# A two-layer encoder with a routed mixture of experts: constant bf16 products on TensorE in its waits, a shorter router, and the gated product in two halves

## The chip, the cores and the metric

The kernel runs on one core of a Trainium2 chip, written by hand for five engines that run their own instruction streams and meet only at semaphores: TensorE (PE), VectorE (DVE), ScalarE (ACT), GpSimd (POOL) and SyncE (SP), which here only issues DMAs. The metric is the device time of one execution in microseconds (us), as the median of several runs.

## What is computed

The input is 512 tokens by 1024 features, in float32. Layer 0 mixes tokens by grouped attention and by a convolution, layer 1 by differential attention. What matters here is what stands behind each mixer, the mixture of experts:

```python
def _hier_moe(h, w_group, b_group, w_expert, b_expert, w1, w3, w2):
    pg = softmax(xt @ w_group + b_group)            # 4 groups
    g_val, g_idx = lax.top_k(pg, 1)
    el = (xt @ w_expert + b_expert).reshape(N, 4, 8)
    pe = softmax(el[arange(N), g_idx])              # 8 experts of the group
    e_val, e_idx = lax.top_k(pe, 2)
    gate = g_val[:, None] * e_val / sum(e_val)
    ...
    def expert_block(args):
        xblk, e = args
        return (silu(xblk @ w1[e]) * (xblk @ w3[e])) @ w2[e]
    ...
```

Each layer has 32 experts of 1024 by 512 (w1 and w3) and 512 by 1024 (w2), 6.3 MB each in float32. Every token goes to two of them.

## The kernel before

**Experts.** The tokens of an expert are put into blocks of 32 slots (some 47 blocks a layer). One pass of the block loop, for block b, runs on PE in this order: the up product of w1 and w3 (64 matmuls, L855, into bank 1), the sums of the block before into the tokens (`token_sums` 0 and 1, L824), a half of the next block's row transposes (L815), two transposes of the gated product `hh` (L869), the other half of the row transposes, the down product with w2 (32 matmuls, L876), and `token_sums` 2 and 3. Beside it ACT takes Silu of half of bank 1 (L1141), DVE multiplies it with the other half into `hh` (L1550), ACT copies the transposed `hh` to `hT` (L1143) and scales the result (L1148); DVE adds the sums to X, four additions of 128x512 at a time (`add_sums`, L1543, twice a block). `token_sums` 2 waits for the first two and the last two additions of the first `add_sums`.

**Weights.** SP loads an expert as three pieces of 2 MB into a ring of 10 pieces. A piece is loaded when the expert whose place it takes has finished its up product (semaphore `s_g1`) or its down product (`s_g2`), and so the ring holds a little over three experts. Most of the first ten pieces of a layer are loaded during the output projection and the router; one waits for the normalised rows to be stored in DRAM (`s_hnst`), piece (3, 0) for the router's last table (`s_gate`), piece (3, 1) for the up product of expert 0.

**Router.** After the output projection PE computes the logits (L573) and signals `s_lgps`. DVE then works through a chain of some 60 small instructions, each waiting for the one before (`link`): logits, largest group, two largest experts, one-hot rows `OH` and their sum `Mb`; PE ranks the tokens of each expert with it (L788) and counts them (L792); DVE makes block counts, PE their running sum (L795); DVE makes `slotsel` and `blksel`, and from them PE makes a table of the token of every slot (64 matmuls, L800), DVE the gather indices `idxI` (L1505). POOL gathers the first rows by them (`gather`, L1644 and L1647), ACT copies them (L1138) and PE transposes them (L815), DVE scales them to `xT` (L1536), and the up product of block 0 can start. Before that row transpose PE has in its queue a second table, with the gate weights (64 matmuls, L806), for which DVE works out the weights (L1509 to L1524) from exponentials that ACT takes (L1126, L1128). ACT takes them after it has normalised three rows of X (POOL does the fourth, L1631), stored them, and waited for the stores (`s_hnst`, L1122).

**Between the layers.** `add_sums` ends the expert stage, ACT squares rows, POOL and DVE normalise them into HN, DVE splits the first weights of the next projection (L368, for `wlo`), PE transposes HN (L597) for ACT and DVE, which make `hi` and `lo` of it, and the dense products (L403) start.

Of the kernel before, what the change touches and what calls it, by code (L numbers as in the profile page):

```python
# [11 lines left out]
P = 128  # L12
T, D = 512, 1024
TT, KD = T // P, D // P
DEPTH = 2
# [6 lines left out]
NG, NPG, NE = 4, 8, 32  # L22
FH = 512
# [26 lines left out]
for _n, _w in (("nmix", 2 * KD), ("nffn", 2 * KD), ("nffr", 2 * KD), ("qn", HD), ("kn", HD), ("convw", 4 * CONV_W), ("convb", 4),  # L50
               ("gng", 4), ("gnb", 4), ("subln", 1), ("lam", 4 * HD), ("relb", 8),
               ("wr", 2 * KD * (NG + NE)), ("br", 2 * (NG + NE))):
    P_COLS[_n] = (_at, _w)
    _at += _w
# [3 lines left out]
def build(nc, x, consts, params, bucket, norm_final, ev_w_in, ev_w_out, od_w_in, od_w_out, w1, w3, w2, out):  # L58
# [9 lines left out]
    with ctx:  # L68
# [22 lines left out]
        keep_size = (16 * KB + 4 * (C_W + P_W) + 3 * KB + 127) // 128 * 128  # L91
# [93 lines left out]
        tl = Region(tail_at, tail_size)  # L185
        slotsel = tl.take("slotsel", [P, 8, SLOT])
        blksel = tl.take("blksel", [P, 8, NBLK + 4])
        blkt = tl.take("blkt", [P, 8, NBLK + 4])
        blkv = tl.take("blkv", [P, 8, NBLK + 4])
# [16 lines left out]
        lg = sm.take("lg", [P, TT, NG + NE])  # L206
        g8 = sm.take("g8", [P, TT, 8])
# [9 lines left out]
        lohi = sm.take("lohi", [P, TT, 2])  # L217
        flip = sm.take("flip", [P, 4, TT])
# [13 lines left out]
        blkf = keep2.take("blkf", [P, NE + 1])  # L232
# [5 lines left out]
        B = [BB[:, i, :] for i in range(8)]  # L238

# [25 lines left out]
        s_gmean, s_gcen, s_gsq, s_gvar, s_grs, s_gnr, s_gy = (sem(n) for n in ("s_gmean", "s_gcen", "s_gsq", "s_gvar", "s_grs", "s_gnr", "s_gy"))  # L265
# [20 lines left out]
        def sems2(name):  # L286
# [3 lines left out]
        s_hnst, s_lgps, s_rt, s_gexp, s_rank, s_cnt, s_nb, s_bst, s_sel, s_idx, s_tabs = (  # L290
            sem(n) for n in ("s_hnst", "s_lgps", "s_rt", "s_gexp", "s_rank", "s_cnt", "s_nb", "s_bst",
# [18 lines left out]
        s_tgc, s_vsel, s_vidx, s_gate = sems2("s_tgc"), sem("s_vsel"), sem("s_vidx"), sem("s_gate")  # L310
# [13 lines left out]
        HN_BASE = (0, TT, 2 * TT - 1, 3 * TT - 1, 4 * TT - 2)  # L324
# [107 lines left out]
        def _(sp):  # L432
# [34 lines left out]
            for l in range(DEPTH):  # L467
# [55 lines left out]
                sp.wait_ge(s_bst, 2 * l + 2)  # L523
# [32 lines left out]
        def _(pe):  # L556
            ident = cst("ident")
            pe.wait_ge(s_ct, 16)

            def rows_to_features(l, half, t):  # L560
# [7 lines left out]
            def logits(l, half, t):  # L568
# [3 lines left out]
                for k in range(4 * half, 4 * half + 4):  # L572
                    last = pe.matmul(norm_bank(l, 0, t)[:, 0:NG + NE], hTf[:, k, t * P:t * P + P], w[:, l, k, :],  # L573
                                     start=k == 0, stop=k == KD - 1)
# [26 lines left out]
            def mixer0():  # L601
# [44 lines left out]
                for c in range(4):  # L646
                    pe.wait_ge(s_cev, c + 1)
                    pe.matmul(B[c][:, :], cst("blk64"), sg0[:, c, :], start=True, stop=True).then_inc(s_gmean, 1)
# [16 lines left out]
                for c in range(4):  # L665
                    pe.wait_ge(s_gsq, c + 1)
                    pe.matmul(B[c][:, :], cst("blk64"), P0[:, c // 2, c % 2, :], start=True, stop=True).then_inc(s_gvar, 1)
# [35 lines left out]
            def mixer1():  # L703
                transposes(2)
# [72 lines left out]
            def router(l):  # L777
# [5 lines left out]

                pe.wait_ge(s_rt, 3 * l + 3)
                pe.wait_ge(s_cbf, 3)
# [4 lines left out]
                last.then_inc(s_rank, 1)  # L790
# [4 lines left out]
                pe.matmul(B[4][:, 0:NE + 1], nbb[:, :], cbf[0:NE, 2, 0:NE + 1], start=True, stop=True).then_inc(s_cnt, 1)  # L795

                pe.wait_ge(s_sel, l + 1)
                for j in range(8):
                    for q in range(NQ):
                        last = pe.matmul(B[5][q * SLOT:q * SLOT + SLOT, 0:NBLK + 4], slotsel[:, j, :], blkt[:, j, :], start=j == 0, stop=j == 7)  # L800
                last.then_inc(s_idx, 1)

                pe.wait_ge(s_vsel, l + 1)
                for j in range(8):
                    for q in range(NQ):
                        last = pe.matmul(B[6][q * SLOT:q * SLOT + SLOT, 0:NBLK + 4], slotsel[:, j, :], blkv[:, j, :], start=j == 0, stop=j == 7)  # L806
                last.then_inc(s_vidx, 1)

            def experts(l):
# [24 lines left out]
                def expert(e, b0, b1, i=0, ahead=True):  # L834
# [9 lines left out]
                    with pe.Fori(b0, b1) as b:  # L844
# [19 lines left out]
                        pe.wait_ge(s_xcp[l], b + 4)  # L864
                        row_transposes((0,))
                        pe.wait_ge(s_tabs, l + 1)
                        pe.wait_ge(s_h[l], b + 1)
                        for a in range(2):
                            last = pe.transpose(B[2][:, 2 * a * SLOT:2 * (a + 1) * SLOT], hh[:, a * P:a * P + P], ident[0:2 * SLOT, 0:2 * SLOT])  # L869
                        last.then_inc(s_htr[l], 1)  # L870
                        row_transposes((1,)).then_inc(s_xtr[l], 1)
                        wait_piece(2)
                        pe.wait_ge(s_hT[l], b + 1)
                        for k in range(FK):
                            for q in range(NQ):
                                last = pe.matmul(B[3][q * SLOT:q * SLOT + SLOT, 0:DQ], hT[:, k, :], WD[slot_of(e, 2)][:, k, q * DQ:q * DQ + DQ],  # L876
                                                 start=k == 0, stop=k == FK - 1)
# [4 lines left out]

                pe.wait_ge(s_xcp[l], 3)
# [7 lines left out]
                for e in range(rest, NE):  # L891
                    bounds = expert(e, *bounds, 0, e < NE - 1)
# [19 lines left out]
        def _(act):  # L912
# [47 lines left out]
            def mixer0():  # L960
# [47 lines left out]
                for c in range(4):  # L1008
                    act.wait_ge(s_gvar, c + 1)
# [94 lines left out]
            def router(l):  # L1104
                for t in range(TT):
                    squares(l, 1, t)
                act.wait_ge(s_rstd, 2 * l + 1)
                act.wait_ge(s_lgps, l + 1)
                def store_rows(t):
                    if t < TT - 1:  # L1110
                        act.wait_ge(s_hn, HN_BASE[2 * l + 1] + t + 1)
                    else:
# [682 lines left out]
```

## Time and profile before

| | |
|---|---|
| median of 3 runs (lowest to highest) | 1543.44 us (1541.41 to 1545.32) |
| the profiled execution: its own time / the span of its instructions | 1543.24 us / 1541.4 us |
| busy: PE / PE weight loads / DVE / ACT / POOL | 85% / 55% / 59% / 35% / 26% of the span |
| granted TensorE clock, mean | 0.932 of full speed |
| DMA | 455.65 MB, a mean of 296 GB/s |

Times within the trace are counted from the start of the span. The execution's own time is 1.8 us longer than its span. Shares of busy time are means over stages that have different limits: a stage's limit is read from that stage alone.

### The profile page before, as it was taken

To read this page: it belongs to the slowest core of one execution; us is meant where nothing else is said; L and a number is where in the kernel's file an instruction comes from. 1 tells how busy PE (TensorE), PEld (TensorE's weight loads), DVE (VectorE), ACT (ScalarE), POOL (GpSimd) and SP (SyncE) were. 2 spreads that over 40 slices of the span, in tenths; PEclk is the share of its full clock that TensorE was granted. 3 is DMA by queue.
4 is the path that set the end of the run, shared out by engine and by line. 5 is a ranking of instruction groups with operands and counts; after the bars stand their busy time and mean duration, and the time that the engine had idled before them with its cause. 6 is when DMAs were issued, how large, how long until landed. Compare 5 with 4: busy or idle time off the path is not lost.

```text
span 1541.4 us, 40500 instructions
## 1 busy us (share of the span) xinstructions
PE 1310.4 (85%) x16222; PEld 854.8 (55%) x16223; DVE 904.5 (59%) x1746; ACT 543.1 (35%) x1026; POOL 403.1 (26%) x552
## 2 busy tenths in 40 slices
PE   7998995977777879996999999959989799977673
PEld 5875684544444545553888545845555455544342
DVE  5475636655555557775433576365776577655445
ACT  4516743322222223333322587222333233322222
POOL 4022302322223233332000133013333233323222
PEclk9999997988899999997999999978999899998897
DMA  4313047999999999995332210878599999999994
GB/s 174 111 57 144 1 192 282 390 425 430 427 428 427 427 428 427 429 426 241 106 109 83 77 37 13 327 273 354 227 424 431 425 391 375 427 426 427 427 427 170
DMA packets 60464, 455.65 MB, mean 296 GB/s; under 512 B 6340, under 2 KB 7936, under 8 KB 27056
## 3 DMA queue, kind: packets, MB, share of 16 engines
q1 hardware_dynamic: 53712, 439.01, 69.3%
q0 software_dynamic: 4896, 8.41, 1.5%
q10 hardware_dynamic: 1728, 6.29, 1.0%
q8 instruction: 108, 1.77, 0.4%
q14 instruction: 20, 0.16, 0.0%
HBM read 452.34 MB, written 6.32 MB: 298 GB/s over the span
## 4 chain that ended last, share of the span: by engine, by line
PE 66%; DMA 21%; DVE 5%; issue 4%; ACT 3%; SPq 1%; POOL 0%; DVEq 0%; POOLq 0%; ACTq 0%
PE bank L403 19%; PE bank L855 19%; DMA wu<-in_w 15%; PE bank L876 8%; PE bank L824 6%; DMA wd<-in_w 4%; PE bank L718 2%; PE bank L730 2%; PE bank L629 2%; PE bank L869 1%; ACT hT L1143 1%; PE bank L815 1%; PE bank L760 1%; PE bank L573 1%; PE bank L683 1%
## 5 line engine op out<-in xcount | busy, mean ns | idle before, releaser
L855 PE MATMUL bank<-wu,xT 128*32 128x256 f32 x6080 | 393.0, 415 | 111.3 <-DMA wu<-in_w 74.1
L1543 DVE TENSOR_TENSOR X<-bank,X 128x512 f32<-128x512 f32 x776 | 480.5, 681 | 5.8 <-PE bank L824 2.8
L855 PEld LDWEIGHTS bank<-wu,xT 128*32 128x32 f32 x6080 | 207.0, 119 | 267.8 <-issue 164.5
L1660 POOL TENSOR_SCALAR Sm<-CT,tgc 128x512 fp32r<-128x512 f32 x96 | 151.0, 1573 | 566.1 <-PE bank L824 566.1
L876 PE MATMUL bank<-wd,hT 128*32 128x256 f32 x3040 | 185.7, 384 | 21.3 <-ACT hT L1143 18.6
L1550 DVE TENSOR_TENSOR hh<-bank,sgate 64x256 f32<-64x256 f32 x95 | 40.4, 426 | 220.8 <-ACT sgate L1141 220.8
L368 DVE TENSOR_TENSOR wlo<-raw,whi 128x512 fp32r<-128x512 f32 (+1 forms) x112 | 76.2, 692 | 131.4 <-ACT whi L360 131.3
L876 PEld LDWEIGHTS bank<-wd,hT 128*32 128x32 f32 x3040 | 107.3, 110 | 71.8 <-issue 35.0
L1148 ACT ACTIVATE yhi<-bank,tgc 128x256 fp32r<-128x256 f32 x95 | 45.0, 473 | 275.7 <-PE bank L824 275.7
L1141 ACT ACTIVATE sgate<-bank 64x256 f32<-64x256 f32 x95 | 35.8, 376 | 289.8 <-PE bank L855 289.8
L1647 POOL DMA_INDIRECT xg<-hn_dram,icol x102 | 112.1, 1099 | 77.8 <-POOL icol L1644 77.8
L824 PE MATMUL bank<-yhi,Sm 32*128 32x256 f32 x1552 | 123.1, 331 | 7.6 <-DMA xg<-hn_dram,icol 5.0
L824 PEld LDWEIGHTS bank<-yhi,Sm 32*128 32x128 f32 x1552 | 75.9, 185 | 87.1 <-DVE X L1543 66.5
L1141 ACT ACT_TABLE_LOAD x95 | 121.9, 1283 | 1.6
L360 ACT ACTIVATE whi<-raw 128x512 fp32r<-128x512 f32 (+1 forms) x112 | 67.8, 615 | 152.1 <-PE bank L403 142.6
L1557 DVE SCALAR_TENSOR_TENSOR ylo<-bank,tgc,yhi 128x256 fp32r<-128x256 f32 x95 | 46.0, 484 | 126.4 <-ACT yhi L1148 126.4
L824 PE MATMUL bank<-ylo,Sm 32*128 32x256 f32 x1552 | 102.8, 278 | 0.0
L403 PE MATMUL bank<-whi,hi 128*128 128x512 f32 x224 | 89.6, 400 | 1.4 <-DVE lo L1194 1.4
L403 PE MATMUL bank<-whi,lo 128*128 128x512 f32 x224 | 87.4, 390 | 0.0
L403 PE MATMUL bank<-wlo,hi 128*128 128x512 f32 x224 | 87.3, 390 | 0.0
L403 PE MATMUL bank<-hi,whi 128*128 128x512 f32 x208 | 81.1, 390 | 0.9 <-DVE lo L1194 0.9
L403 PE MATMUL bank<-hi,wlo 128*128 128x512 f32 x208 | 81.0, 389 | 0.0
(228 smaller groups left out, 1675.2 us busy)
## 6 DMA issues: line engine op xcount, KB each, us to landing
wu<-in_w SPq DMA_DIRECT2D x124, 2048.0 KB, 29.4
wd<-in_w SPq DMA_DIRECT2D x64, 2048.0 KB, 28.4
raw<-in_od_w_in SPq DMA_DIRECT2D x12, 1024.0 KB, 5.1
wu<-in_w SPq DMA_DIRECT2D x8, 1024.0 KB, 29.3
raw<-in_ev_w_in SPq DMA_DIRECT2D x6, 1024.0 KB, 5.1
raw<-in_ev_w_out SPq DMA_DIRECT2D x4, 1024.0 KB, 7.9
hn_dram<-HN ACTq DMA_DIRECT2D x8, 512.0 KB, 5.8
raw<-in_od_w_out SPq DMA_DIRECT2D x4, 1024.0 KB, 10.0
```

The source lines that it names most:

```text
L360: act.activation(chunked(whi[:, u % 4, 0:w], G, False), chunked(raw[:, c % 2, k % 4, 0:w], G, True), ACT.Copy).then_inc(s_uhi, 1)
L368: dve.tensor_tensor(chunked(wlo[:, u % 4, 0:w], G, False), chunked(raw[:, c % 2, k % 4, 0:w], G, True), chunked(whi[:, u % 4, 0:w].bitcast ...
L403: last = pe.matmul(b, lhsT, rhs, start=(k == 0 and n == 0), stop=(k == KD - 1 and n == 2))
L824: last = pe.matmul(B[bank + q][:, t % 2 * DQ:t % 2 * DQ + DQ], Sm[q * SLOT:q * SLOT + SLOT, t * P:t * P + P], part[q * SLOT:q * SLOT + SLO ...
L855: last = pe.matmul(B[1][q * SLOT:q * SLOT + SLOT, 0:HH], xT[:, k, :], WU[slot_of(e, q // 2)][:, k, q % 2 * HH:q % 2 * HH + HH], start=k == ...
L876: last = pe.matmul(B[3][q * SLOT:q * SLOT + SLOT, 0:DQ], hT[:, k, :], WD[slot_of(e, 2)][:, k, q * DQ:q * DQ + DQ], start=k == 0, stop=k == ...
L1141: act.activation(sgate[2 * SLOT:P, :], B[1][0:2 * SLOT, 0:HH], ACT.Silu).then_inc(s_sg[l], 1)
L1148: act.activation(yhi[:, :], B[3][:, 0:DQ], ACT.Copy, scale=tgc[:, 1:2]).then_inc(s_yev[l], 1)
L1543: dve.tensor_tensor(xq, B[bank + q][:, :].rearrange("p (t c) -> p t c", t=2), xq, ALU.add).then_inc(signal, 1)
L1557: dve.scalar_tensor_tensor(out=ylo[:, :], in0=B[3][:, 0:DQ], scalar=tgc[:, 1:2], in1=yhi[:, :].bitcast(F32), op0=ALU.mult, op1=ALU.subtrac ...
L1647: pool.indirect_dma_start(out=xg[:, odd, :], out_offset=None, in_=hn_dram[l].rearrange("t (q c) -> (t q) c", q=NQ), in_offset=bass.Indirec ...
L1660: pool.tensor_scalar(Sm[:, :], iotaT, tgc[:, 0:1], None, ALU.is_equal).then_inc(s_sel1[l], 1)
```

## The change

Six edits. (1) `keep_running(bank, n)` puts n bf16 products of constants (128x128 by 128x256, into a bank that nobody reads then) into PE's stream: 30 behind the logits, 18 before the table of slots, 30 behind the table of weights, 18 before the last expert, and 30 at the start of layer 1's mixer. (2) The logits get four empty columns, so that the group's maximum is read from them directly; scaling and bias become one instruction for each 128 tokens, and several instructions of the router that went over halves or tiles become one; the ranks are compared with the thresholds while PE sums the block counts, and those counts take two instructions instead of five; the smaller-and-larger ordering of the two experts goes; the tables are made from `slott` and `slotv` (32 wide) instead of `blkt` and `blkv` (68 wide). (3) The normalised rows are all ACT's, two of them in a buffer of their own (`HNA`), so that ACT starts when the row scales are there and not when the logits are. (4) The first two gathers take their indices from `idxI` without a copy. (5) Silu, gated product, its transposes and `hT` go in two halves, columns of even and of odd place, and the down product takes the k of the first half first. (6) Some semaphores are merged.

```diff
+            def keep_running(bank, n):
+                for _ in range(n):
+                    pe.matmul(bank[:, 0:2 * P], cbf[:, 1, :], cbf[:, 0:2, :].rearrange("p j c -> p (j c)"), start=True, stop=True)
...
             def mixer1():
+                pe.wait_ge(s_mo[0], NQ)
+                keep_running(B[1], 30)
                 transposes(2)
...
                 last.then_inc(s_lgps, 1)
+                pe.wait_ge(s_cbf, 3)
+                keep_running(B[(1, 7)[l]], 30)
                 pe.wait_ge(s_rt, 3 * l + 3)
...
                 pe.matmul(B[4][:, 0:NE + 1], nbb[:, :], cbf[0:NE, 2, 0:NE + 1], start=True, stop=True).then_inc(s_cnt, 1)
-                pe.wait_ge(s_sel, l + 1)
+                keep_running(B[(1, 7)[l]], 18)
+                pe.wait_ge(s_sel, 2 * l + 1)
...
+                        for a in range(2):
+                            pe.wait_ge(*((s_tabs, l + 1), (s_ct, 16))[a])
+                            pe.wait_ge((s_h, s_h2)[a][l], b + 1)
+                            pe.transpose(hh_t[a], hh[:, a * P:a * P + P], ident[0:2 * SLOT, 0:2 * SLOT]).then_inc(s_htr[l], 1)
+                            if a == 0:
+                                pe.wait_ge(s_xcp[l], b + 4)
+                            last = row_transposes((a,))
+                        last.then_inc(s_xtr[l], 1)
                         wait_piece(2)
+                        for a in range(2):
+                            pe.wait_ge((s_hT, s_hT2)[a][l], b + 1)
+                            for c in range(2):
+                                k = 2 * c + a
...
+                keep_running(B[2], 30)
                 pe.wait_ge(s_xcp[l], 3)
                 row_transposes((0, 1)).then_inc(s_xtr[l], 1)
...
+                    if e == NE - 1:
+                        keep_running(B[2], 18)
                     bounds = expert(e, *bounds, 0, e < NE - 1)
...
+                act.wait_ge(s_rsq, 2 * TT * (l + 1))
+                act.wait_ge(s_rstd, l + 1)
+                for t in range(TT):
+                    if t == 2:
+                        act.wait_ge(s_lgps, l + 1)
+                    act.activation(norm_rows(t).rearrange("q (k p) -> q k p", k=KD), X[:, t, :].rearrange("q (p k) -> q k p", k=KD),
                                    ACT.Copy, scale=stats[:, 8 + t:9 + t]).then_inc(s_hn, 1)
...
+                    for a in range(2):
+                        act.activation(sgate[2 * SLOT:P, a * P:a * P + P], B[1][0:2 * SLOT, 0:HH].rearrange("q (p a) -> q a p", a=2)[:, a, :], ACT.Silu
+                                       ).then_inc(s_sg[l], 1)
...
-                link(dve.tensor_tensor(lg[:, :, :], lgp, bcast(stats[:, 8:12], NG + NE), ALU.mult))
-                link(dve.tensor_tensor(lg[:, :, :], lg[:, :, :], br, ALU.add))
-                link(dve.tensor_copy(g8[:, :, 0:NG], lg[:, :, 0:NG]))
                 for t in range(TT):
+                    (link if t == TT - 1 else count)(dve.scalar_tensor_tensor(out=lg[:, t, :], in0=B[first + t][:, 0:NL], scalar=stats[:, 8 + t:9 + t],
+                                                                              in1=br, op0=ALU.mult, op1=ALU.add))
...
+                link(dve.tensor_scalar(nbk[:, 1:1 + NTHR], cst("thr")[0:NE, :], B[3][0:NE, 0:1], 1.0, ALU.is_lt, ALU.add,
+                                       accum_out=nbk[:, NTHR + 2:NTHR + 3]))
...
-                pool.tensor_scalar(HN[:, TT - 1, :].rearrange("q (k p) -> q k p", k=KD), X[:, TT - 1, :].rearrange("q (p k) -> q k p", k=KD),
-                                   stats[:, 8 + TT - 1:8 + TT], None, ALU.mult).then_inc(s_rstd, 1)
...
-                gather(0, 0)
-                gather(1, 1)
+                for b in range(2):
+                    pool.wait_ge(s_xcp[l], b + 1)
+                    rows_of(idxI[:, b:b + 1], b)
```

## Rows read from the trace of the kernel before

**Rows 1.** Two stretches: us, PE busy (x), granted clock, DMA share, GB/s.

```profile
272.00:700.00 428.00, 357.15 (x5704) 0.92 1.01 425
1098.00:1115.00 17.00, 16.40 (x284) 1.00 0.04 14
```

**Rows 2.** The timeline of SP's DMA issues in layer 1: start, us, engine, line.

```profile
1115.16 0.33 SPq L447 DMA_DIRECT2D wu<-in_w  x1
...
1274.74 0.33 SPq L447 DMA_DIRECT2D wu<-in_w  x1
```

**Rows 3.** The chain that ended last, in order of time: start, us, what.

```profile
270.66 5.85 PE bank L855 x64
...
715.65 3.50 PE bank L876 x32
...
732.44 2.40 DVE wlo L368 x4
...
735.65 122.64 PE bank L403 x540
...
1044.75 6.21 PE bank L855 x64
...
1212.42 6.01 PE bank L855 x64
```

**Rows 4.** The timeline of layer 0's router: start, us, engine, line, [idle before, releaser].

```profile
246.32 1.98 DVE L1443 TENSOR_TENSOR lg<-lg,PR 128x144 f32<-128x144 f32 x1
...
254.07 0.45 PE L788 MATMUL bank<-Mb,cbf 128*128 128x32 bf16 x10 [8.13 <-DVE Mb L1474]
...
260.92 2.04 PE L800 MATMUL bank<-blkt,slotsel 128*32 128x68 f32 x64 [4.17 <-DVE blkt L1503]
...
266.26 2.04 PE L806 MATMUL bank<-blkv,slotsel 128*32 128x68 f32 x64 [3.30 <-DVE blkv L1524]
...
268.30 0.66 PE L815 MATMUL bank<-CT,xs 128*128 128x128 f32 x2
```

**Rows 5.** Groups of DVE's instructions in that router: busy us, mean ns of one.

```profile
L1503 DVE TENSOR_TENSOR blkt<-blksel,CT 128x544 f32<-128x544 f32 x1 | 0.7, 725 | 0.0
...
L1456 DVE TENSOR_TENSOR elw<-lg,ohg 128x32 f32<-128x32 f32 x4 | 0.5, 187 | 0.0
```

**Rows 6.** The timeline of ACT in layer 0's router.

```profile
259.87 0.42 ACT L1123 ACTIVATE yhi<-CT 128x256 fp32r<-128x256 f32 x1 [7.65 <-DMA hn_dram<-HN]
...
260.61 1.28 ACT L1126 ACT_TABLE_LOAD   x1
```

**Rows 7.** The stores to `hn_dram`: the time from issue to landing.

```profile
DMA to landing us min/median/max: 4.8/5.8/7.1
```

**Rows 8.** Stretches of layer 0's router and first block, columns as in rows 1.

```profile
246.00:247.80 1.80, 0.00 (x0) 1.00 1.06 451
248.00:270.60 22.60, 5.60 (x145) 0.50 0.78 274
270.70:275.00 4.30, 4.30 (x44) 0.50 0.91 385
```

**Rows 9.** The timeline of layer 1's router, the table of weights.

```profile
1040.61 2.04 PE L806 MATMUL bank<-blkv,slotsel 128*32 128x68 f32 x64 [3.33 <-DVE blkv L1524]
```

**Rows 10.** The timeline of one block in layer 1, from its up product on.

```profile
1238.91 3.66 PE L855 MATMUL bank<-wu,xT 128*32 128x256 f32 x64
...
1242.63 0.38 ACT L1141 ACTIVATE sgate<-bank 64x256 f32<-64x256 f32 x1 [1.38 <-PE bank L855]
...
1243.50 2.48 DVE L1543 TENSOR_TENSOR X<-bank,X 128x512 f32<-128x512 f32 x4
...
1244.38 1.93 PE L876 MATMUL bank<-wd,hT 128*32 128x256 f32 x32 [0.20 <-ACT hT L1143]
```

**Rows 11.** ACT reading rows of 1024 straight (L919) and at a stride (L1116).

```profile
L919 ACT ACTIVATE HN<-X 128x1024 f32<-128x1024 f32 x12 | 12.6, 1051 | 17.1 <-DVE X L1543 13.2 <-DMA X<-in_x 3.7
...
L1116 ACT ACTIVATE HN<-X,stats 128x1024 f32<-128x1024 f32 x6 | 12.4, 2123 | 8.6 <-PE bank L573 8.6
```

More of the change, by code:

```diff
@@ L22 @@
 NG, NPG, NE = 4, 8, 32
+NGP = 8
+NL = NGP + NE
 FH = 512
@@ L185, in build @@
         tl = Region(tail_at, tail_size)
+        HNA = tl.take("HNA", [P, 2, D])
+        tl = Region(rows_at, 8 * KB)
         slotsel = tl.take("slotsel", [P, 8, SLOT])
+        slott = tl.take("slott", [P, 8, SLOT])
+        slotv = tl.take("slotv", [P, 8, SLOT])
         blksel = tl.take("blksel", [P, 8, NBLK + 4])
-        blkt = tl.take("blkt", [P, 8, NBLK + 4])
-        blkv = tl.take("blkv", [P, 8, NBLK + 4])
         thrm = tl.take("thrm", [P, 8, NTHR])
@@ L205, in build @@
         sm.take("spare", [P, T])
-        lg = sm.take("lg", [P, TT, NG + NE])
-        g8 = sm.take("g8", [P, TT, 8])
+        lg = sm.take("lg", [P, TT, NL])
+        gd = sm.take("gd", [P, TT, NG])
         gm = sm.take("gm", [P, TT, 8])
@@ L647, in mixer0 @@
                     pe.wait_ge(s_cev, c + 1)
-                    pe.matmul(B[c][:, :], cst("blk64"), sg0[:, c, :], start=True, stop=True).then_inc(s_gmean, 1)
+                    pe.matmul(B[c][:, :], cst("blk64"), sg0[:, c, :], start=True, stop=True).then_inc(s_gmom, 1)
                 N = A_HEADS // 2 * TT
@@ L666, in mixer0 @@
                     pe.wait_ge(s_gsq, c + 1)
-                    pe.matmul(B[c][:, :], cst("blk64"), P0[:, c // 2, c % 2, :], start=True, stop=True).then_inc(s_gvar, 1)
+                    pe.matmul(B[c][:, :], cst("blk64"), P0[:, c // 2, c % 2, :], start=True, stop=True).then_inc(s_gmom, 1)
                 pe.wait_ge(s_qT, 4)
@@ L1474, in router @@
                 dve.tensor_tensor(Mb[:, :, :], OH[:, :, 0, :], OH[:, :, 1, :], ALU.add).then_inc(s_rt, 1)
-                dve.wait_ge(s_rank, l + 1)
+                dve.wait_ge(s_cnt, 3 * l + 1)
                 rp = B[2][:, 0:TT * NE].rearrange("p (t e) -> p t e", t=TT)
-                for j in range(2):
-                    (link if j else count)(dve.tensor_tensor(pk[:, :, j, :], OH[:, :, j, :], rp, ALU.mult))
+                link(dve.tensor_tensor(pk[:, :, :, :], OH[:, :, :, :], rp.unsqueeze(2).broadcast_to([P, TT, 2, NE]), ALU.mult))
@@ L1770, in pack_params @@
     put("relb", d["rel_bias"], 32)
-    wr = np.concatenate([d["moe_w_group"], d["moe_w_expert"]], axis=2)
-    put("wr", wr.reshape(2, KD, P, NG + NE).transpose(2, 0, 1, 3).reshape(P, -1))
-    put("br", np.concatenate([d["moe_b_group"], d["moe_b_expert"]], axis=1).reshape(1, -1))
+    wr = np.concatenate([d["moe_w_group"], np.zeros((2, D, NGP - NG), np.float32), d["moe_w_expert"]], axis=2)
+    put("wr", wr.reshape(2, KD, P, NL).transpose(2, 0, 1, 3).reshape(P, -1))
+    put("br", np.concatenate([d["moe_b_group"], np.full((2, NGP - NG), -3.0e38, np.float32), d["moe_b_expert"]], axis=1).reshape(1, -1))
     return pr
```

183 lines of the change are left out of this document (77 added, 106 removed).

## The prediction, made before the change was run

> **What bounds the kernel now.** I read the slices of the page first, for where DMA is full, then windows over the expert stages, SP's timeline where DMA stops, the chain that ended last, and the timelines of the two routers, of one block and of the step between the layers.
>
> In layer 0's experts DMA is full from 272 to 700 us, at 425 GB/s, while PE is busy 357 of 428 us [rows 1]. Work saved on PE there is worth nothing: the stage ends a fixed time after its stream of weights starts, and that start is SP's load of piece (3, 1), let go by the up product of block 0 (5.85 us from 270.66, done at 276.5 [rows 3]). What makes that product end earlier moves the whole layer.
>
> Layer 1 is different. From 1098 to 1115 DMA moves 14 GB/s while PE is 96% busy [rows 1]: the ring is full and the blocks are the limit. DMA goes on at 1115.16, and after a second stop at 1274.74 [rows 2], each time when an up product ends. From block 0's up product (1044.75 plus 6.21, done at 1050.96) to 1115.1 there are 8 block periods of 8.02 us; from the up product that starts at 1212.42, when its weights have landed, to 1274.7 there are 7 more [rows 3]. So layer 1 gains what block 0 gains, and 15 times what a block gains. Behind 1276 DMA is full again, as in rows 1.
>
> **The DVE chain of the router.** The logits' bias (1.98 us beside POOL's row [rows 4]), the scaling and a copy become four short instructions, which I estimate at 0.5 together: 2.0 saved. Eight small products and sums of 0.19 us become two of about 0.3 [rows 5], the ordering of the experts goes, one-hot rows go in one: another 0.8. So `Mb` is there 2.8 us sooner and L788 starts at 251.2 instead of 254.07 [rows 4]. The block counts lose three linked steps (0.5), the comparison with thresholds hides behind PE's running sum (0.6), and `slott` takes the place of `blkt` (0.73 us [rows 5], for about 0.4): with small change 1.5. PE can start the first table (L800) at 256.6 instead of 260.92, 4.3 sooner. What the table costs depends on the clock (2.04 us at the low level [rows 4], perhaps 1.1 at the high one), and the 18 products ahead of it could hold it back by 0.6. I take the table finished 4 us sooner: at 259.0 in layer 0, 1033 in layer 1. The first gather then saves its copy too, some 0.6.
>
> **What is late next: the table of weights.** The row transposes for block 0 stand behind L806 in PE's queue. In layer 0 L806 ends at 268.30 and the transposes start at 268.30 [rows 4], so that table is already as late as the gather. Behind the first table DVE has 7 linked steps and a 32-wide product instead of 10 and a 68-wide one, 1.2 us less. In layer 1 L806 would start at 1034.9 instead of 1040.61 [rows 9]. In layer 0 DVE must wait for ACT's exponentials: ACT waits for the row stores until 259.87, clears two tiles and loads a table for 1.28 us [rows 6]. Its longest landing, 7.1 us [rows 7], puts the last store's issue at about 252.8. ACT's four rows begin some 2 us sooner than its three did and end at about the same time, so the last store goes out at 252.3, but the others two us earlier; I take the shorter landings, 4.8 to 5.8 us [rows 7]: 257.1 to 258.1, so exponentials at about 260 and L806 at 261.8. At 2.04 us each, the tables of weights end at 263.85 and 1036.95.
>
> **The 30 products ahead of the row transposes.** These come in PE's order between L806 and the transposes, and so whatever they take counts. The dense stream runs 540 matmuls of 512 columns in 122.64 us at the high clock [rows 3], 0.227 each; 256 columns are then about 0.114, and twice that, less a little, 0.215 at the low level. So 30 take 3.4 to 6.5 us. The clock at that point: in layer 0 it was still full at 247.8, PE having done nothing since 246.0, then at 0.50 (the level of 1.2 GHz) through all the small products of the router, the two tables included, and it rose only at 275, some 4.5 us into block 0's up product [rows 8]. The new products leave PE idle for about 1.9 us before L788 and 2 to 3 us before L806, so I expect the low level there. If the rise comes as long after L806's start as it came after the up product's, 2.5 us of the 30 pass at the low level (12 products) and 18 at the high one (2.1): 4.6 us. The transposes then start at 268.4 in layer 0 (0.1 late) and 1041.5 in layer 1 (1.1 sooner): nearly all that the router saved is spent here. Without the products the transposes would follow the table of weights at once.
>
> In return block 0's up product runs at the high level, 3.66 [rows 10] for 5.85 and 6.21: 2.2 and 2.55 sooner. **Layer 0: 2.1; layer 1: 3.6.** Everything behind block 0 in layer 0 rests on DMA, which has room: only two pieces, 10 us of it, lie between the row stores and 276.5.
>
> **A block.** From the up product's end at 1242.57 to the down product at 1244.38 [rows 10] PE waits on Silu, product, transposes and copy. With halves the first chain starts the down product about 0.36 sooner if half a Silu takes 0.27 (an estimate: the whole takes 0.38 for 256 columns [rows 10], and not all of that can be halved), and the second half arrives before it is wanted. But DVE's two products end a little later than one, `add_sums` (2.48 us) ends 3.46 to 3.65 after the up product, and `token_sums` 2 waits for its last two additions: that leaves 0.22 a block. With a half Silu at the whole one's 0.38 [rows 10] 0.05 is left. The bounds are 0 and 0.36; I take 0.15, between the two worked cases. **15 periods: 2.25.**
>
> ACT would read every second column of bank 1. The only strided read of ACT in the trace is in SBUF: 1024 elements in 2123 ns for 1051 straight [rows 11]; no run here shows one in PSUM. The Trainium skill, "Advanced Engine Details and Errata", section PSUM Cachelines, says that two consecutive float32 share a line and should be contiguous for best throughput; by that rule the halves would cost 0.38 each, and this edit would be worth 0.75 us instead of 2.25.
>
> **The small terms.** Between the layers DVE splits weights until 734.84 (732.44 plus 2.40) and the dense products start at 735.65 [rows 3], so faster transposes gain at most 0.1; 30 products from 725.7 on, started at the low level, end near 731 and could cost 0.2 (2.3 if they stay low). The last expert's down product in layer 0 took 3.50 us [rows 3] for the usual 1.93 [rows 10]; 18 products a whole expert earlier change that only by luck: 0.2 saved. In layer 1 the same 18 stand before an up product that ran in two halves just ahead of the last weights: 0.2 lost. Sum 0.2 lost. The merged semaphores, four empty logits columns and ACT's fourth row (covered by DVE's chain, which ends after it; else up to 2 us on the stores) are put at nothing.
>
> **Sum:** 2.1 + 3.6 + 2.25 - 0.2 = 7.75 us less than the profiled execution's 1543.24: 1535.5. The median shown, 1543.44, is the same within 0.2.
>
> **Rivals.** *(a) The Silu halves cost what the whole cost*, as the sentence on PSUM lines would have it: for it ACT's strided row [rows 11], against it DVE's read of the same columns, at the pace of a straight one. 15 x 0.05 = 0.75: 1537.
> *(b) The clock stays up from the logits to the experts.* For it, 48 products fill half of PE's idle time in the router; against it, two gaps as long as that after which it fell. Then tables take 1.1 and the 30 products 3.4: block 0's up product ends 4.7 sooner in layer 0 and 6.8 in layer 1; with 2.25 for the blocks, 1529.5, and with the best block 1526.
> *(c) The change does not do what it says:* the 30 products run at the low level throughout (6.5 us), so that layer 0 gains 0.2, layer 1 1.85, the blocks 0.75, less 1 for the step between layers: 1541.5.
> *(d) Slower: products of constants do not lift the clock.* As in (c), and block 0's up product stays at 5.85 and 6.21: 2.0 late in layer 0, 0.7 in layer 1, 2.3 between the layers, the blocks gain nothing: 1548. It decides as soon as the 30 products last longer than about 4.5 us in layer 0 with no faster product behind them. For it: 5.6 us of PE work in the router left the clock at 0.50 [rows 8]; against it: those were small products with gaps, the new ones stand without a gap.
>
> **Numbers.** Forecast 0.36, (a) 0.20, (b) 0.22, (c) 0.15, (d) 0.07. A measurement of this kernel tells 0.3% (4.6 us) from no change. Faster by more than that: all of (b), 0.92 of the forecast, 0.8 of (a): 0.71. Within it: the rest of these and nearly all of (c): 0.21. Slower: (d) and a little of (c): 0.08. The range leaves out (d) and the edges: 1526 to 1542.
>
> **What the new profile would show.** Right: L800 at least 3.5 us sooner after the logits; the 30 products of `keep_running` ending after ACT's first copy of rows in both layers, the row transposes right behind them; block 0's up product at 3.7 us; periods of 7.8 to 7.95 us in layer 1's full-ring stretches; DMA full without a gap in layer 0 from block 0 on, and still two stops in layer 1. Wrong: products that are done before the rows are there, or a granted clock of 1.00 through the router (then (b)); an up product of block 0 still near 6 us (then (d)); a period of 7.7 or of 8.0 us; a DMA gap in layer 0, which would take the gain of its router away.

## The result

The changed kernel takes 1533.25 us (median of 7 runs, 1531.42 to 1537.78) beside 1544.22 of the kernel before (7 runs): a ratio of 0.9942, 95% interval 0.9930 to 0.9954, so 0.6% faster. Ratios and their intervals come from all the runs of both kernels, those before run alongside; they are not the quotient of the two medians, which is 0.9929 here. The forecast was 1535.5 in a range of 1526 to 1542. The profiled execution took 1531.85 us, with a span of 1529.8 (11.6 less) and a mean granted clock of 0.944 for 0.932.

Windows over both expert stages after the change, columns as in [rows 1], and SP's issues at the two points where layer 1's weights go on, as in [rows 2]:

```profile
270.00:697.00 427.00, 361.16 (x5720) 0.92 1.00 424
1088.00:1104.00 16.00, 15.75 (x276) 1.00 0.06 25
```

```profile
1104.80 0.33 SPq L450 DMA_DIRECT2D wu<-in_w  x1
...
1262.63 0.33 SPq L450 DMA_DIRECT2D wu<-in_w  x1
```

The limits stand where they stood: layer 0 is full of DMA from its first block on, layer 1 stops twice, and goes on 10.4 and 12.1 us sooner than before.

Layer 0's router, PE's timeline and then that of ACT, SP and POOL, for [rows 4] and [rows 6]:

```profile
255.84 1.49 PE L812 MATMUL bank<-blksel,slott 128*32 128x68 f32 x64
262.35 2.04 PE L818 MATMUL bank<-blksel,slotv 128*32 128x68 f32 x64 [5.01 <-DVE slotv L1528]
264.32 4.66 PE L566 MATMUL bank<-cbf 128*128 128x256 bf16 x30
268.82 0.38 PE L827 MATMUL bank<-CT,xs 128*128 128x128 f32 x2
269.72 3.66 PE L867 MATMUL bank<-wu,xT 128*32 128x256 f32 x64 [0.52 <-DVE xT L1540]
```

```profile
258.35 0.37 SPq L452 DMA_DIRECT2D wd<-in_w  x1
258.36 0.42 ACT L1142 ACTIVATE yhi<-CT 128x256 fp32r<-128x256 f32 x1 [7.35 <-DMA hn_dram<-HN]
259.23 1.27 POOL L1646 DMA_INDIRECT xg<-hn_dram,idxI  x1 [16.51 <-DMA hn_dram<-HN]
265.77 0.42 ACT L1157 ACTIVATE xs<-xg 128x256 f32<-128x256 f32 x1 [5.06 <-DMA xg<-hn_dram,idxI]
```

The same points in the kernel before:

```profile
259.86 0.37 SPq L449 DMA_DIRECT2D wd<-in_w  x1
264.55 1.26 POOL L1647 DMA_INDIRECT xg<-hn_dram,icol  x1 [0.88 <-POOL icol L1644]
267.74 0.42 ACT L1138 ACTIVATE xs<-xg 128x256 f32<-128x256 f32 x1 [5.53 <-DMA xg<-hn_dram,icol]
```

The gather was issued 4.3 us sooner after the logits (14.3 us for 18.6), as soon as the row stores had landed, but its rows were copied only 1.0 us sooner (21.2 for 22.2): from issue to copy it took 6.5 us for 3.2. It now leaves within a microsecond of a 2 MB weight piece that waits for the same stores, where before it came 4.7 us behind that piece's issue.

The 30 products (L566) last 4.66 us, and the transposes behind them start 2.6 us after ACT has copied the gathered rows (265.77 plus 0.42). The granted clock rises within them; two windows over their first and last part (columns as in [rows 1]):

```profile
264.40:266.70 2.30, 2.30 (x12) 0.50 1.18 354
267.20:268.70 1.50, 1.50 (x16) 1.00 0.91 371
```

The up product then starts 0.90 us after the transposes; before, with the same transposes in front, it was 2.36 (268.30 to 270.66, [rows 3, 4]). Layer 1's router, for [rows 9]:

```profile
1029.83 2.04 PE L818 MATMUL bank<-blksel,slotv 128*32 128x68 f32 x64 [2.94 <-DVE slotv L1528]
1031.80 4.92 PE L566 MATMUL bank<-cbf 128*128 128x256 bf16 x30
1036.55 0.38 PE L827 MATMUL bank<-CT,xs 128*128 128x128 f32 x2
1037.67 3.66 PE L867 MATMUL bank<-wu,xT 128*32 128x256 f32 x64 [0.74 <-DVE xT L1540]
```

Layer 0's last down product, the step to layer 1 and its first dense product, for [rows 3]:

```profile
711.96 1.93 PE L891 MATMUL bank<-wd,hT 128*32 128x256 f32 x32 [1.21 <-DMA wd<-in_w]
720.50 5.25 PE L566 MATMUL bank<-cbf 128*128 128x256 bf16 x30 [1.17 <-DVE X L1547]
...
730.39 0.47 PE L406 MATMUL bank<-hi,whi 128*128 128x512 f32 x1 [1.15 <-DVE lo L1216]
```

One block of layer 1, for [rows 10], and the group of all half Silus (its mean is 263 ns):

```profile
1045.56 3.66 PE L867 MATMUL bank<-wu,xT 128*32 128x256 f32 x64
1049.29 0.43 ACT L1161 ACTIVATE sgate<-bank 64x128 f32<-64x128 f32 x2 [1.36 <-PE bank L867]
1050.12 2.48 DVE L1547 TENSOR_TENSOR X<-bank,X 128x512 f32<-128x512 f32 x4
1050.92 1.93 PE L891 MATMUL bank<-wd,hT 128*32 128x256 f32 x32
1053.46 3.66 PE L867 MATMUL bank<-wu,xT 128*32 128x256 f32 x64
```

```profile
L1161 ACT ACTIVATE sgate<-bank 64x128 f32<-64x128 f32 x190 | 41.0, 263 | 293.1 <-PE bank L867 293.1
```

A period (one up product's start to the next) is 7.90 us for 8.02, and the down product starts 1.70 us after the up product's end (1.81 before).

Where the 11.6 us of the span came from, by differences between the two traces, in us:

| stretch | before | after | difference |
|---|---|---|---|
| start to end of layer 0's logits | 245.94 | 244.96 | -1.0 |
| logits to end of block 0's up product, layer 0 | 30.57 | 28.42 | -2.15 |
| from there to the start of layer 0's last down product | 439.14 | 438.58 | -0.6 |
| from there to layer 1's dense products | 20.00 | 18.43 | -1.57 |
| from there to the end of layer 1's logits | 284.61 | 284.54 | -0.1 |
| logits to end of block 0's up product, layer 1 | 30.70 | 26.40 | -4.3 |
| from there to layer 1's last down product | 463.80 | 461.76 | -2.0 |
| from there to the end | 26.6 | 26.7 | +0.1 |

### The profile page after: what moved, and what is told of

It reads as the page before. It is cut to its first block, busy times and chain, and to the rows that moved or that the text cites. A ratio compares the mean times of both kernels' runs of the same rounds, so it can differ in the third digit from the quotient of the medians.

```text
span 1529.8 us, 41656 instructions
## 1 busy us (share of the span) xinstructions
PE 1340.6 (88%) x16444; PEld 863.2 (56%) x16445; DVE 902.6 (59%) x1799; ACT 570.7 (37%) x1218; POOL 394.8 (26%) x550
## 4 chain that ended last, share of the span: by engine, by line
PE 68%; DMA 20%; issue 4%; DVE 3%; ACT 2%; POOL 1%; SPq 0%; DVEq 0%; ACTq 0%; POOLq 0%
PE bank L867 20%; PE bank L406 19%; DMA wu<-in_w 16%; PE bank L891 8%; PE bank L836 6%; PE bank L827 2%; DMA wd<-in_w 2%; PE bank L879 2%; PE bank L740 2%; PE bank L728 2%; PE bank L637 2%; PE bank L770 1%; DMA hn_dram<-HN 1%; DVE X L1547 1%; PE bank L566 1%
## 5 line engine op out<-in xcount | busy, mean ns | idle before, releaser
L867 PE MATMUL bank<-wu,xT 128*32 128x256 f32 x6080 | 388.9, 412 | 114.0 <-DMA wu<-in_w 78.6
L1555 DVE TENSOR_TENSOR hh<-bank,sgate 64x128 f32<-64x128 f32 x190 | 47.5, 289 | 213.3 <-ACT sgate L1161 213.3
L1161 ACT ACTIVATE sgate<-bank 64x128 f32<-64x128 f32 x190 | 41.0, 263 | 293.1 <-PE bank L867 293.1
L1646 POOL DMA_INDIRECT xg<-hn_dram,icol x98 | 108.6, 1108 | 74.7 <-POOL icol L1654 74.7
L891 PEld LDWEIGHTS bank<-wd,hT 128*32 128x32 f32 x3040 | 89.1, 109 | 61.8 <-DMA wd<-in_w 1.6
```

Of the source, the lines that this page charges most:

```text
L867: last = pe.matmul(B[1][q * SLOT:q * SLOT + SLOT, 0:HH], xT[:, k, :], WU[slot_of(e, q // 2)][:, k, q % 2 * HH:q % 2 * HH + HH], start=k == ...
L1161: act.activation(sgate[2 * SLOT:P, a * P:a * P + P], B[1][0:2 * SLOT, 0:HH].rearrange("q (p a) -> q a p", a=2)[:, a, :], ACT.Silu).then_in ...
L1555: dve.tensor_tensor(hh[:, a * P:a * P + P], B[1][2 * SLOT:P, 0:HH].rearrange("q (p a) -> q a p", a=2)[:, a, :], sgate[2 * SLOT:P, a * P:a ...
L1646: pool.indirect_dma_start(out=xg[:, odd, :], out_offset=None, in_=hn_dram[l].rearrange("t (q c) -> (t q) c", q=NQ), in_offset=bass.Indirec ...
```

## The experiments

The theory after this comparison: the products ahead of the row transposes work twice, by the clock and by the 1.5 us that went between transposes and up product. I put the latter down to PE's instruction stream: when the products still run after the rows are there, the stream gets past the transposes and through the set-up of the block loop meanwhile. The rivals: the router's shorter chain alone, the clock alone, or nothing but the products.

**Products and router apart.**

`e1_no_products`: all five `keep_running` calls gone from the changed kernel. 

> The changed kernel without any constant product. Theory A (the products give a little, all of it at three places): row transposes start when the gathered rows are copied, but PE's set-up stands again between them and block 0's up product and that product is back near 5.9 us, so that it ends about 1.0 us later than in the changed kernel in layer 0 and 2.4 in layer 1; the last down product of layer 0 is back at 3.5 us (1.6 later); between the layers 0.2 comes back. 1533.2 + 4.8 = 1538.0. Rival B (the products cost what they return, as the terms of the prediction have it for layer 0): 1533 to 1534.5. Rival C (nearly all of the gain is the products'): 1541 or more.

`e2_no_row_products`: only the 30 ahead of the row transposes gone.

```diff
-                keep_running(B[2], 30)
                 pe.wait_ge(s_xcp[l], 3)
                 row_transposes((0, 1)).then_inc(s_xtr[l], 1)
```

> The changed kernel without the 30 products ahead of the first row transposes; the other products stay. Theory A (while these products run, PE's own stream gets past the set-up of the block loop, which before took some 1.3 us between the transposes and the up product): transposes 2.5 us sooner in layer 0 and 1.3 in layer 1, but 2.3 to 2.4 us from their start to the up product instead of 0.9 to 1.1, and an up product of 5.8 to 6.2 us: its end 1.0 us later in layer 0, 2.4 in layer 1, so 1536.6. Rival B (the clock's gain alone, no set-up hidden): the distance from transposes to up product stays at about 1.0, its end 0.4 us sooner in layer 0 and 1.1 later in layer 1: 1534.0.

`e4_before_plus_products`: the same calls in the kernel before, nothing else. 

> The kernel before with the constant products alone, at the same six places in PE's order. Theory A: 30 products behind the table of weights, which is late here, put the transposes off by 4.6 to 4.9 us; 2.2 to 2.5 come back from the up product and 1.3 from the set-up, so that it ends 1.0 us later in layer 0 and 1.2 in layer 1; 1.6 come back at the last down product of layer 0; 0.2 are lost between the layers: 0.8 us slower than the kernel before, 1545.0. Rival C (the products carry the gain whatever the router does): 1539. Rival D (the clock does not rise with them): 1550.

Measured beside 1543.89 of the kernel before: 1538.60 without products (ratio 0.9961, 0.9948 to 0.9974), 1538.43 without the 30 (0.9956, 0.9940 to 0.9973), and 1540.52 for products alone (0.9983, 0.9973 to 0.9993). PE in layer 0 without products, and with products alone:

```profile
262.08 2.04 PE L814 MATMUL bank<-blksel,slotv 128*32 128x68 f32 x64 [4.65 <-DVE slotv L1521]
266.13 0.66 PE L823 MATMUL bank<-CT,xs 128*128 128x128 f32 x2 [2.01 <-ACT xs L1150]
268.51 5.91 PE L863 MATMUL bank<-wu,xT 128*32 128x256 f32 x64 [1.72 <-issue]
```

```profile
264.84 1.16 PE L815 MATMUL bank<-blkv,slotsel 128*32 128x68 f32 x64 [3.30 <-DVE blkv L1536]
265.93 5.09 PE L563 MATMUL bank<-cbf 128*128 128x256 bf16 x30
...
271.75 3.66 PE L864 MATMUL bank<-wu,xT 128*32 128x256 f32 x64 [0.52 <-DVE xT L1548]
```

Without products the transposes wait for the gathered rows, not for the table, and 1.72 us of "issue" (PE waits for nothing that the profile shows) and a slow up product follow. By the medians the 30 are worth 5.2 us (1538.43 against 1533.25) and the rest of the change 5.5; by the ratios, whose intervals overlap, the 30 are worth only 2 to 3. In the two traces the routers differ by 4.8 us (the sums below). How large the 30 products' share of the whole gain is, is not settled. The other products gain nothing without them (first against second kernel). Products alone gained where I expected a loss of 0.8: in layer 0 those ahead of the first table lifted the clock for both tables (1.15 and 1.16 us for 2.04 each), which I had left out; in layer 1 the second table stayed at 2.04.

**Where the products stand.**

`e5_products_ahead_of_table` and `e6_split_products`, in one cut:

```diff
+                keep_running(B[(1, 7)[l]], 30)
                 pe.wait_ge(s_sel, 2 * l + 2)
...
-                keep_running(B[2], 30)
+                keep_running(B[2], 22)
```

Both have the 30 ahead of the table of weights. Behind it the first has none, the second 22 (the last line is the second's alone).

> The changed kernel with its 30 products moved from behind the table of weights to ahead of it, where PE waits some 5 us for DVE's weights in layer 0 and 2.9 in layer 1; none stand between that table and the row transposes. Theory A (the products are worth two things: the clock, and the time for which PE's stream can get ahead behind transposes that already have their rows): the table takes 1.2 us instead of 2.0 and the transposes start with the rows, 2.2 us sooner in layer 0 and 1.3 in layer 1, but the set-up of 1.3 us stands again between them and the up product, and so the up product starts about 1.2 us sooner in layer 0 and no sooner in layer 1; if it runs at 3.7 us the kernel takes 1532, if the clock falls again in the 2 us before the rows are there and it runs at 5.9, 1536. Rival B (what counts is only that the products are out of the way): 1530.

> The changed kernel with 30 products ahead of the table of weights and 22 instead of 30 behind it. Theory A (the products ahead of the table lift the clock, those behind it last until the rows are there, and PE's set-up is hidden behind them): table 1.2 us, 22 products 2.5 us at the high clock, transposes at 266.2 instead of 268.8 in layer 0 and some 0.7 us sooner in layer 1, 0.9 us from them to an up product of 3.66 us: its end 1.9 us sooner in layer 0 and 0.7 in layer 1, 1530.6. Rival B (the clock is low there whatever stands ahead): table 2.0 and 22 products at 0.215, 4.7 us, nothing gained in layer 0, up to 2 us lost in layer 1, and an up product near 5 us: 1535 to 1537.

They took 1539.16 (0.9969, 0.9952 to 0.9986) and 1537.22 (0.9968, 0.9958 to 0.9978) beside 1542.80, where the changed kernel, run with them, took 1532.36 (0.9936, 0.9921 to 0.9951). The first is beyond theory A's slower case, the second at rival B's time, but not for its reason. Layer 0 of the first, layer 1 of the second:

```profile
262.63 1.16 PE L819 MATMUL bank<-blksel,slotv 128*32 128x68 f32 x64 [2.32 <-DVE slotv L1528]
266.61 0.66 PE L828 MATMUL bank<-CT,xs 128*128 128x128 f32 x2 [2.82 <-ACT xs L1157]
268.91 6.52 PE L868 MATMUL bank<-wu,xT 128*32 128x256 f32 x64 [1.65 <-issue]
```

```profile
1031.95 2.58 PE L566 MATMUL bank<-cbf 128*128 128x256 bf16 x22
1038.04 0.44 PE L828 MATMUL bank<-CT,xs 128*128 128x128 f32 x2 [3.51 <-ACT xs L1158]
1040.18 6.32 PE L868 MATMUL bank<-wu,xT 128*32 128x256 f32 x64 [1.70 <-issue]
```

The clock does rise early, as expected (the first's table takes 1.16 us, the second's 22 products 2.58), and is at the low level again (0.50 granted) when the up product starts: PE waits 2.8 and 3.5 us for the rows, and 1.65 and 1.70 us of "issue" follow the transposes. In layer 0 of the second, where the 22 ended after the rows were there, the up product took 3.66 us. So the theory needs one more clause: the products have to outlast the rows.

**How many.** `e9_outlast_rows` has (22, 55) by layer in place of the 22, `e10_sixty` 60 in place of the changed kernel's 30, `e11_eighteen_in_layer0` (18, 30).

> 30 products ahead of the table of weights in both layers, behind it 22 in layer 0 and 55 in layer 1. Theory A2 (what counts is that the products last until the gathered rows are there, anywhere from 20.2 to 22.6 us after the logits in layer 1's traces so far; products that end sooner leave PE idle, lose the clock and uncover the set-up): 55 take 6.3 us at the high clock and end near 1038.3, transposes at once, 0.9 us to an up product of 3.66 us: it ends 28 us after the logits instead of 31.5 with 22, and the kernel takes 3.5 us less than with 22: 1533.7. Rival B2 (products ahead of the table are harmful by themselves, or the length behind it does not matter): 1537.

> The changed kernel with 60 instead of 30 products behind the table of weights, in both layers. Theory A2: the rows are there before the 60 are done, so the second 30 stand on the path at the high clock, 0.114 us each: 3.4 us in layer 0 and 3.4 us in layer 1, less up to 1.5 in layer 1 when its rows are late: 1538 to 1540. Rival B2 (products there cost nothing, the path runs elsewhere): 1533.

> The changed kernel with 18 instead of 30 products behind the table of weights in layer 0; layer 1 as it is. Theory A2: in layer 0 the rows were there 2.2 to 2.6 us before the 30 products were done; 12 of them, at 0.114 us, are 1.37 too many; with 18 they still outlast the rows, the clock is up, and the up product ends 1.3 us sooner: 1531.6 where the changed kernel has 1532.9. Rival B2 (the clock has not risen by then or falls again, and the up product takes 5 us or more): 1533 to 1535.

Beside 1542.20 they took 1533.68 (0.9948, 0.9935 to 0.9961), 1540.59 (0.9996, 0.9985 to 1.0008) and 1532.76 (0.9947, 0.9934 to 0.9960). Layer 0 and layer 1 of the kernel with 22 and 55:

```profile
262.79 2.58 PE L566 MATMUL bank<-cbf 128*128 128x256 bf16 x22
265.55 0.44 PE L828 MATMUL bank<-CT,xs 128*128 128x128 f32 x2 [0.18 <-ACT xs L1158]
267.87 5.29 PE L868 MATMUL bank<-wu,xT 128*32 128x256 f32 x64 [1.88 <-issue]
...
1033.69 6.18 PE L566 MATMUL bank<-cbf 128*128 128x256 bf16 x55
1039.71 0.38 PE L828 MATMUL bank<-CT,xs 128*128 128x128 f32 x2
1040.61 3.66 PE L868 MATMUL bank<-wu,xT 128*32 128x256 f32 x64 [0.52 <-DVE xT L1541]
```

One execution has both cases. In layer 0 the 22 fell short by 0.18 us: 2.32 us from transposes to up product, and 5.29 for that. In layer 1 the 55 outlasted the rows by 2.0: 0.90 and 3.66.

A tie lies between these, in layer 1 of the changed kernel's second profile (`after_again`, below), ACT's copy of the rows first and then PE's timeline:

```profile
1035.93 0.42 ACT L1157 ACTIVATE xs<-xg 128x256 f32<-128x256 f32 x1 [7.05 <-DMA xg<-hn_dram,idxI]
...
1032.51 4.05 PE L566 MATMUL bank<-cbf 128*128 128x256 bf16 x30
1036.40 0.44 PE L827 MATMUL bank<-CT,xs 128*128 128x128 f32 x2
1038.49 3.66 PE L867 MATMUL bank<-wu,xT 128*32 128x256 f32 x64 [1.65 <-issue]
```

The rows were copied at 1036.35, and the transposes followed the products at 1036.40 without a wait. The clock held (3.66), but the 2.09 us to the up product stood in full. So ending with the rows saved the clock alone. In the 28 routers of the fourteen traces the up product never starts less than 0.90 us after the transposes, nor less than 2.36 us (layer 0) or 2.09 us (layer 1) after the first copy of the rows ends. By these two floors the products hide all that they can when the transposes start some 1.2 to 1.5 us after that copy (an estimate: the second floor less the first).

The 60 ended the up product 32.2 us after the logits in layer 0 and 29.9 in layer 1, 3.8 and 3.5 later than 30 did: products beyond that cost their full time. The 18 gained nothing that can be measured, where I expected 1.3 us, and the trace says why:

```profile
264.69 3.71 PE L566 MATMUL bank<-cbf 128*128 128x256 bf16 x18
```

They passed at the low level (0.206 us each), since the clock rose only at their end; left out were 12 that would have run fast, and the up product ended 28.15 us after the logits, for 28.4 and 28.1 with 30.

**The halves.** `e3_whole_product`: Silu, product, transposes and copy whole again in the changed kernel. 

> The changed kernel with Silu, gated product, its transposes and copy in one piece again, as in the kernel before. Theory A (the halves are worth what the block period lost, 8.02 to 7.91, in 15 periods of layer 1): period 8.02, 1533.2 + 1.7 = 1534.9. Rival B (the halves do nothing and the shorter period comes from something else in the change): period 7.91, 1533.2. Rival C (they are worth more than the 15 periods, in the blocks that wait for weights too): 1536.5 or more.

`e12_halves_alone`: the halves alone in the kernel before. The cut shows the Silu; the product, its transposes and the copy are halved likewise, with the semaphores that this needs.

```diff
-                    act.activation(sgate[2 * SLOT:P, :], B[1][0:2 * SLOT, 0:HH], ACT.Silu).then_inc(s_sg[l], 1)
+                    for a in range(2):
+                        act.activation(sgate[2 * SLOT:P, a * P:a * P + P], B[1][0:2 * SLOT, 0:HH].rearrange("q (p a) -> q a p", a=2)[:, a, :], ACT.Silu
+                                       ).then_inc(s_sg[l], 1)
...
```

> The kernel before with Silu, gated product, its transposes and copy in two halves, and the semaphores merged that this needs; no products, the router as before. Theory A (a block of layer 1 gets 0.11 us shorter, and 15 periods count): periods of 7.91 us, 1543.4 - 1.7 = 1541.7. Rival B (nothing reaches the time, for the clock of the up products that waited for weights outweighs it): 1543.4. Rival C (they are worth more, in the blocks that wait for weights too): 1540.

The whole product took 1534.37 (0.9936, 0.9923 to 0.9949), the halves alone 1542.31 (0.9995, 0.9983 to 1.0007). Up products in layer 1 of either, the whole first:

```profile
1046.97 3.66 PE L867 MATMUL bank<-wu,xT 128*32 128x256 f32 x64
1054.98 3.66 PE L867 MATMUL bank<-wu,xT 128*32 128x256 f32 x64
```

```profile
1062.84 3.66 PE L857 MATMUL bank<-wu,xT 128*32 128x256 f32 x64
1070.74 3.66 PE L857 MATMUL bank<-wu,xT 128*32 128x256 f32 x64
...
1153.50 6.30 PE L857 MATMUL bank<-wu,xT 128*32 128x256 f32 x64 [3.49 <-DMA wu<-in_w]
```

The period follows the halves, 8.01 without and 7.90 with them, but the kernel's time does not show it: the whole product is 1.1 and 2.0 us above the changed kernel's two medians with the same ratio as one of them, the halves alone gain nothing that can be measured, and their interval, -2.6 to +1.1 us, holds the 1.7 expected too. Behind the first stop an up product that waited for weights takes 3.66 us or 4.9 to 6.5, as the clock stands (6.30 in the last line, 3.66 at that place in the whole product's kernel). From the first stop to the second took 155.7 to 159.6 us over all traces, without order by the halves. What the halves are worth in the time stays open below some 2 us.

**The last expert and the step between the layers.** `e8_no_last_no_between`: the 18 and the 30 products there gone. 

> The changed kernel without the 18 products ahead of the last experts and the 30 between the layers. Theory A (the 1.6 us that layer 0's last down product lost, 3.50 to 1.93, come from the 18 products; those between the layers give nothing, because DVE's split of the weights ends last there): down product 3.3 to 3.5, 18.4 becomes 20.1 from its start to the dense products, 1533.2 + 1.6 = 1534.8. Rival B (the clock of that down product is chance, as the prediction had it, and the products between the layers cost 0.2): 1533.0. Rival C (the products between the layers are worth the time of the row transposes too, 5.1 to 3.7): 1536.

`after_again` is the changed kernel run beside it. 

> The changed kernel itself, beside the others on the same chip: 1533.2 us, layer 0's logits done between 244.4 and 245.5 us (they were done anywhere from 244.5 to 245.9 in the traces so far, with and without products, so that up to 1 us of the first difference is chance).

Without them 1535.21 (0.9954, 0.9939 to 0.9969), beside 1532.36 for the changed kernel; its trace:

```profile
711.74 1.93 PE L889 MATMUL bank<-wd,hT 128*32 128x256 f32 x32
```

The down product ran in 1.93 us without the 18, and in 3.31 and 3.62 with them in the kernels with 18 and with 22 and 55. Over all traces it took 1.93 in seven of ten with the 18 and in one of four without: they do not decide its clock, and whether they make 1.93 likelier is open. From its start to the dense products there are 19.77 us here; with the products it was 18.43 in one execution of the changed kernel and 19.50 in the other. These stretches account for 0.3 to 1.3 of the 2.9 us between the medians; another 1.2 to 1.4 lie in the routers (table below), where this kernel has no edit.

**The sum over both routers.** From logits to the end of block 0's up product in one trace of each kernel, against the ratio of its runs:

| kernel | layer 0 + layer 1, us | ratio |
|---|---|---|
| changed, second profile | 28.1 + 26.5 = 54.6 | 0.9936 |
| changed | 28.4 + 26.4 = 54.8 | 0.9942 |
| 18 in layer 0 | 28.1 + 27.0 = 55.1 | 0.9947 |
| without last expert's and the step's | 28.5 + 27.5 = 56.0 | 0.9954 |
| whole product | 29.2 + 27.1 = 56.3 | 0.9936 |
| 22 and 55 | 29.0 + 28.4 = 57.4 | 0.9948 |
| no products | 30.0 + 28.8 = 58.8 | 0.9961 |
| split, 22 and 22 | 28.1 + 31.5 = 59.6 | 0.9968 |
| without the 30 | 30.5 + 29.1 = 59.6 | 0.9956 |
| products alone | 30.0 + 30.3 = 60.3 | 0.9983 |
| ahead of the table | 30.5 + 30.3 = 60.8 | 0.9969 |
| before | 30.6 + 30.7 = 61.3 | 1 |
| halves alone | 31.0 + 31.0 = 62.0 | 0.9995 |
| 60 | 32.2 + 29.9 = 62.1 | 0.9996 |

The order is nearly that of the ratios: most of the change's gain (6.6 of some 9 to 11 us) is made there. No version here was measurably faster than the changed kernel.

## Why the prediction was right, and where it was not

**Right in the sum and in what bounds the kernel.** Layer 0 gained 2.15 us by block 0's up product (forecast 2.1), layer 1 4.3 (3.6), the rest of layer 1 2.0 (2.25). The first table started 10.9 us after the logits for 15.0, 4.1 sooner (forecast 4.3). The 30 products took 4.66 and 4.92 us (4.6), the up product 3.66.

**The step of the prediction that failed**, though the sum came out, is the sentence that without the products the transposes would follow the table of weights at once, so that "nearly all that the router saved is spent here". The next thing late is not the table but the gathered rows: with no products the transposes started 21.7 us after the logits in both layers (at 266.13 in layer 0, 2.01 us behind the table's end). The forecast had no term for how long the gather takes: 6.4 to 8.5 us from issue to copy in the 22 routers with the shorter chain, 2.9 to 5.2 in the six with the old one. That the weight piece issued beside it is the cause fits the rows above, but no run kept the two apart.

Of the products' time only 2.6 us in layer 0 came after the rows, and in layer 1, where the rows were copied at 1035.56, about 1.0. In return they hid 1.5 us in layer 0 and 0.9 in layer 1 (2.36 and 2.06 us from transposes to up product became 0.90 and 1.12), a term the sum did not have. So beyond the clock they cost 1.2 us net in layer 0 and nothing in layer 1. That layer 0's 2.1 came out is luck: the hidden 1.5 balanced another miss. The transposes came 1.5 us later after the logits than before, not 0.1, because the last row store took until 258.35 to land; ACT waited 7.35 us for it. I had counted on the shorter landings of [rows 7], which are those of both layers: layer 0's four stores alone took 5.1 to 7.1 us before, with a median of 6.3.

Two sums were loose as well. Layer 1's table of weights, by the terms given (4 and 1.2 us sooner), would start at 1035.4 and not 1034.9; it started 5.45 us sooner after the logits. And rival (b)'s 4.7 us for layer 0 is about 4.2 by its own terms.

**A block** gave 0.12 us for 0.15, 1.8 for 15 periods, but not in the way forecast: the down product came 0.11 us sooner and not 0.36, straight behind PE's four transposes, and `add_sums` ended 3.38 us after the up product (3.41 before), not 3.46 to 3.65. The half Silu, 263 ns, is the 0.27 I had estimated, and rival (a) falls. The Trainium skill, "Advanced Engine Details and Errata", section PSUM Cachelines, asks for two consecutive elements; here 128 elements at a stride of two took 263 ns where 256 straight ones took 376 before (and a straight copy of 128, L1143, 277), so these traces show no penalty for ACT's read.

**Small terms:** put at 0.2 lost, they were 1.57 gained by the down product's clock (1.93 us for 3.50), with nothing from the 30 products behind it: from its end to the dense products it is 16.50 us in both traces. The forecast had priced that clock, as luck, at 0.2. Another 1.0 us, ahead of layer 0's logits, comes from no edit that a trace shows and may be chance: the logits were done anywhere from 244.2 to 245.9 us in the fourteen traces.

**The other rivals:** (b) fell, the clock was at 0.50 again at the table of weights (2.04 us). (c) and (d) fell, the clock rose within the products.

## What to carry to other kernels

Filler work on TensorE ahead of a late input pays when it lasts a little beyond the input's arrival, here by some 1.2 to 1.5 us. In layer 1, 22 products that ended 3.5 us before the rows made the up product end 3.2 us later than 55 that outlasted them by 2.0. In the one router where the products ended with the rows, they kept the clock but hid no set-up, and everything beyond costs its full time. Before pricing what a wait's removal gives, look for the input that is late next, here the landing of a store and a gather, and price the filler against that; and ask whether that input, started sooner, still takes as long.

## What was not expected of the hardware

What stands between PE's wait for the rows and the up product counts from the rows' arrival and not from the transposes: at least 2.09 us in layer 1 and 2.36 in layer 0 from the end of the rows' copy, in all 28 routers. Where the rows came last, PE sat idle for 1.40 to 1.88 us of it just before the up product, mostly as "issue". It is hidden only behind work that still runs after the rows are there (then 0.90 us from transposes to up product). I take it for the set-up of the block loop, which stands there in PE's stream; which instruction holds the stream, the profile does not show. The Trainium skill, "Perfetto Trace Analysis", section Sequencer Loop, has engine instructions pushed into a queue, where they wait for their semaphores. By that alone the stream could go on behind the waiting transposes too, and the rows with a wait do not agree (2.07 to 2.38 us from transposes to up product).

A gather issued 4.3 us sooner brought its rows only 1.0 us sooner in layer 0 (issue to copy 6.5 us for 3.2). It now runs beside a 2 MB weight piece; that this is the reason is not tested.
